# Hymba decoder block on one core: only tile 0 is projected ahead of its attention, tile 1's projection blocks are spread, and three query blocks stay in SBUF

## The chip, the cores and the metric

The kernel runs on one core of a Trainium2 chip, as one program. The time is the device time in microseconds (us). TensorE (PE) multiplies matrices, VectorE (DVE) and ScalarE (ACT) work on elements, GpSimd (POOL) issues the indirect gathers, SyncE (SP) issues most plain transfers, ScalarE some. All transfers run on the 16 DMA engines of the core. Everything is float32.

## What is computed

One decoder layer over 512 tokens of 1024 channels. The lines that set the work:

```python
h = rms_norm(x); p = h @ W_in          # one projection, columns for both mixers
y_nsa  = nsa(...)    # 8 heads x 64; per head compressed, selected and window attention, ALiBi
y_rwkv = rwkv7(...)  # 8 heads x 64; per-channel decay, delta-rule state; shifts each token by one
x = x + concat(y_nsa, y_rwkv) @ W_out
# PEER, h = rms_norm(x): product keys, 8 heads, the 16 best of 128*128 experts each
s = einsum('bthcd,hckd->bthck', (h @ w_q), sub_keys); s_top, i_top = top_k(s, 16)
best, j = top_k(s_top[0][:, None] + s_top[1][None, :], 16); gates = softmax(best)
act = gelu(einsum('cd,ckd->ck', h, u[experts]))
x = x + einsum('ck,ckd->cd', act * gates, v[experts]); out = rms_norm(x)
```

Compression (part of the attention) needs the keys and values of all 512 tokens: windows of 32 tokens, plus a position term, through a layer of 128 hidden units, gelu, and a second layer. The rest of the projection can be made tile by tile.

## The kernel before

**Tiles.** The tokens form four tiles of 128. Tile t is normalised, projected, goes through attention, recurrence and output projection (`attention(t)`, `recurrence(t)`, `mixed(t)`, in this order `before(t)`, 86 stages in all), and then its 8 PEER heads are worked off. One head of one tile is a unit n (32 units), and a unit has 16 ticks. In a tick GpSimd gathers one row of `peer_u` per token into one of 8 buffers and one row of `peer_v` into one of 8 others (`get_u` L503, `get_v` L514; 512 KB each), VectorE forms a dot product (`dot`, L1834), and TensorE adds weighted rows (`add_rows`, L1012, four rows at a time). All 512 ticks together gather 537 MB.

**The opening.** Ahead of the first tick lies all that tile 0 needs. The projection has 22 blocks (`ORDER`): 14 of 128 channels for the recurrence (`CR + c`), the compressed keys and values (`CKC`, `CVC`), two more key blocks (`CKS`, `CKW`) and four of queries (`CQ`). Each takes a weight block of 512 KB from `w_ch` through a ring of three (SP, `load`, L345), and is eight matmuls into one of two PSUM banks (L556), with ScalarE copying it out and VectorE mixing each recurrence row with its shifted self (L1514 to L1518). The blocks cover 256 tokens, tiles 0 and 1; `CKC` and `CVC` cover all 512. Four further products make the token-major values (`w_tok`, L587), the compression's hidden layer is L566, its window additions on VectorE L1482. What tile 1 needs is stored to DRAM (`mixed_rows`, `query_rows`).

**The order.** Each engine has its own program, and all of them interleave the same generators in the same places; a semaphore wait holds an engine's whole queue. `opening` runs 16 of 26 stages of the projection alone, the other ten each with one stage of the recurrence, then attention with the recurrence beside it, then `mixed(0)`. In the ticks, `Ahead` runs the stages of tiles 1 to 3 by the table `AHEAD` (tile 1 in ticks 0 to 94, tile 2 in 96 to 220, tile 3 in 224 to 348), and the function `due_later` runs the later projection: 20 blocks of 256 tokens for tiles 2 and 3 (`LATER`), each two steps of three ticks, so a block every six ticks from tick 4 to 124 (L599 on TensorE; ScalarE copies, stores to DRAM and loads the next weights; VectorE mixes). For every unit SP loads two query blocks with their keys (`wq_sk`, 576 KB each, L413) into two buffers, 64 loads in all, since each tile uses the same 16 blocks again. `queries` is L967.

## Time and profile before

| | |
|---|---|
| runs of the kernel before | 1853.45 us, median of 3 (1852.69 to 1858.8) |
| profiled execution | 1853.95 us, span 1852.2 us |
| TensorE, VectorE, ScalarE, GpSimd busy | 1278.0, 1144.5, 486.2, 987.6 us |
| granted TensorE clock, mean | 0.801 of full speed |
| moved by DMA | 635.33 MB, mean 343 GB/s |
| first use of a gathered row | 276.75 us |

The profile divides the span into 40 slices; a digit is the busy share in tenths:

```
PE   6999876876898687758866787588754444444333
DVE  3334327666765668488766775877666666666650
DMA  5430238899989999999999999999999999999996
```

TensorE's busy time counts from the start of an instruction to a modelled end, so a wait inside a run of matmuls can look like work. The chain of waits is the sequence of work and waits that ended last, followed back from the end. A float32 matmul has two records.

### The profile page before, as it was taken

Reading aid. Unit: us, or ns where it says so; the run is one execution under the profiler, and the core shown is the slowest. Engines: PE = TensorE matmul, PEld = TensorE weight load, DVE = VectorE, ACT = ScalarE, POOL = GpSimd, SP = SyncE. Lnnn points to the kernel's source line nnn. Section 1 sums busy time; section 2 is a strip of 40 time slices with the busy share of each in tenths; the row PEclk is TensorE's granted clock in tenths of the full one; section 3 lists DMA queues with packets and bytes.
Section 4 is the critical chain, followed back from the end, with each engine's and each line's share of the span. In section 5 each row is a group of like instructions: output and inputs, shape, how many; then the busy total and the mean of one; then the engine's idle time right before and its main releaser. Section 6 shows DMA issues by size and latency. Waiting matters only on the chain.

```text
span 1852.2 us, 22134 instructions
## 1 busy us (share of the span) xinstructions
PE 1278.0 (69%) x7318; PEld 794.6 (43%) x7318; DVE 1144.5 (62%) x3184; ACT 486.2 (26%) x1554; POOL 987.6 (53%) x1075
## 2 busy tenths in 40 slices
PE   6999876876898687758866787588754444444333
PEld 5888644554674454436632344266322112212000
DVE  3334327666765668488766775877666666666650
ACT  1134412443112335422122454331121111111001
POOL 3000003564534567567656666666567666666773
PEclk9999876897988888779876797798877776666667
DMA  5430238899989999999999999999999999999996
GB/s 210 137 117 1 101 113 297 314 411 336 351 301 381 391 391 409 392 380 409 380 413 409 409 409 409 368 380 385 413 409 409 409 409 390 409 409 409 405 409 237
DMA packets 176000, 635.33 MB, mean 343 GB/s; under 512 B 20240, under 2 KB 26384, under 8 KB 174480
## 3 DMA queue, kind: packets, MB, share of 16 engines
q0 software_dynamic: 147456, 536.94, 74.1%
q1 hardware_dynamic: 18560, 79.73, 11.4%
q10 hardware_dynamic: 9872, 17.26, 2.6%
q8 instruction: 60, 0.98, 0.2%
q14 instruction: 52, 0.43, 0.1%
HBM read 626.11 MB, written 5.64 MB: 341 GB/s over the span
## 4 chain that ended last, share of the span: by engine, by line
PE 42%; DMA 21%; DVE 17%; POOL 9%; issue 7%; ACT 3%; ACTq 0%; SPq 0%; POOLq 0%; DVEq 0%
DMA sb<-in_peer_v,sb 13%; PE ps L1012 8%; DVE sb L1834 8%; DMA sb<-in_peer_u,sb 7%; PE ps L967 6%; PE ps L717 5%; POOL sb L514 4%; PE ps L556 4%; POOL sb L503 4%; PE ps L599 4%; PE ps L625 2%; PE ps L930 2%; PE ps L654 1%; PE ps L709 1%; PE ps L975 1%
## 5 line engine op out<-in xcount | busy, mean ns | idle before, releaser
L503 POOL DMA_INDIRECT sb<-in_peer_u,sb x512 | 486.3, 950 | 459.2 <-DVE sb L1819 252.8
L1834 DVE CUSTOM_DVE_ANT_0 sb<-sb,ps 128x1024 f32<-128x1024 f32 x512 | 619.8, 1214 | 165.6 <-DMA sb<-in_peer_u,sb 164.4
L514 POOL DMA_INDIRECT sb<-in_peer_v,sb x512 | 485.7, 949 | 385.9 <-PE ps L1012 238.4
L1012 PE MATMUL ps<-sb 128*32 128x512 f32 x2048 | 355.8, 827 | 353.7 <-DMA sb<-in_peer_v,sb 353.7
L1012 PEld LDWEIGHTS ps<-sb 128*32 128x32 f32 x2048 | 72.6, 135 | 539.8 <-issue 536.4
L967 PE MATMUL ps<-sb 128*128 128x128 f32 x1024 | 158.4, 323 | 26.4 <-ACT sb L1370 20.4
L967 PEld LDWEIGHTS ps<-sb 128*128 128x128 f32 x1024 | 151.2, 236 | 36.5 <-issue 36.0
L717 PE MATMUL ps<-sb 128*128 128x128 f32 (+1 forms) x960 | 126.1, 288 | 1.7 <-DVE sb L1593 1.2
L717 PEld LDWEIGHTS ps<-sb 128*128 128x128 f32 x960 | 118.6, 202 | 15.4 <-issue 11.6
L1378 ACT ACTIVATE sb<-sb 128x32 f32<-128x32 f32 x512 | 112.8, 307 | 1.6 <-issue 0.6
L1563 DVE CUSTOM_DVE_ANT_0 sb<-ps,sb 128x32 f32<-128x32 f32 (+4 forms) x96 | 37.0, 385 | 101.1 <-PE ps L625 61.2
L625 PE MATMUL ps<-sb 64*128 64x32 f32 (+4 forms) x192 | 74.1, 470 | 23.3 <-DVE sb L1563 23.0
L556 PE MATMUL ps<-sb 128*128 128x256 f32 x384 | 87.5, 387 | 2.1 <-DVE sb L1467 1.7
L1184 ACT COPY sb<-ps 128x512 f32<-128x512 f32 x76 | 44.4, 586 | 165.2 <-PE ps L677 56.2
L599 PE MATMUL ps<-sb 128*128 128x256 f32 x320 | 81.8, 413 | 2.6 <-ACT sb L1163 1.7
L556 PEld LDWEIGHTS ps<-sb 128*128 128x128 f32 x384 | 73.6, 194 | 14.4 <-issue 2.3
L599 PEld LDWEIGHTS ps<-sb 128*128 128x128 f32 x320 | 65.0, 208 | 18.1 <-issue 8.4
L930 PE MATMUL ps<-sb 128*128 128x512 f32 x128 | 65.5, 654 | 5.7 <-DMA sb<-in_w_out 4.8
L1593 DVE TENSOR_TENSOR sb<-ps,sb 128x512 f32<-128x512 f32 x56 | 36.6, 685 | 45.9 <-PE ps L717 26.3
L1163 ACT COPY sb<-ps 32x128 f32<-32x128 f32 (+4 forms) x96 | 34.9, 364 | 105.9 <-PE ps L637 85.0
L1751 DVE MAX8 sb<-sb 128x8 f32<-128x128 f32 x64 | 15.5, 283 | 72.3 <-ACT sb L1353 72.3
L1598 DVE TENSOR_TENSOR sb<-ps,sb 128x512 f32<-128x512 f32 x56 | 37.9, 688 | 34.1 <-PE ps L717 32.9
(254 smaller groups left out, 1632.1 us busy)
## 6 DMA issues: line engine op xcount, KB each, us to landing
sb<-in_wq_sk SPq DMA_DIRECT2D x64, 576.0 KB, 7.8
sb<-in_w_out SPq DMA_DIRECT2D x8, 2048.0 KB, 11.3
sb<-in_w_ch SPq DMA_DIRECT2D x22, 512.0 KB, 4.3
sb<-in_w_ch ACTq DMA_DIRECT2D x20, 512.0 KB
sb<-in_peer_u,sb POOLq DMA_INDIRECT x512, 8.9
sb<-in_peer_v,sb POOLq DMA_INDIRECT x512, 8.8
sb<-in_x SPq DMA_DIRECT2D x8, 512.0 KB, 8.1
sb<-mixed_rows SPq DMA_DIRECT2D x3, 896.0 KB, 9.3
```

What stands on the lines that cost most here:

```text
L503: pool.indirect_dma_start(u_ring[:, s, :], None, K.peer_u, bass.IndirectOffsetOnAxis(ap=idx[:, n % 4, j:j + 1], axis=0)).then_inc(u_in[s], 16)
L514: pool.indirect_dma_start(v_ring[:, s, :], None, K.peer_v, bass.IndirectOffsetOnAxis(ap=idxT[:, n % 4, g:g + 1], axis=0)).then_inc(v_in[s] ...
L556: mm = pe.matmul(ps[:, b, at:at + HALF], ring[:, i % 3, c, :], hT[:, c, :], start=(c == 0), stop=(c == DC - 1))
L599: mm = pe.matmul(ps[:, b, 0:HALF], ring2[:, j % 2, c, :], hT_b[:, c, :], start=(c == 0), stop=(c == DC - 1))
L625: pe.matmul(ps[:, BS, 0:width(t, br)], B.q[half, pair, :], keys_, start=True, stop=True).then_inc(score_out, 1)
L717: mm = pe.matmul(ps[:, BANK[f"{name}{g}"], c * n:(c + 1) * n], lhs[:, c, :], r_[:, c, :], start=True, stop=True)
L930: mm = pe.matmul(ps[:, B5 + half, :], yT[:, c, :], w_out[:, c, half * 512:(half + 1) * 512], start=(c == 0), stop=(c == DC - 1))
L967: mm = pe.matmul(ps[:, 4, s * P:(s + 1) * P], wq[:, s, c, :], h2T[:, c, :], start=(c == 0), stop=(c == DC - 1))
L1012: mm = pe.matmul(ps[32 * j:32 * j + 32, half, :], block[:, n % 2, 4 * j + q, :], v_ring[:, p % RING, half * 512:(half + 1) * 512], start=F ...
L1184: Ar.done(copy(dst, bank(BANK[name])), name)
L1378: b = f(block[:, n % 2, g, :], place[:, g % 4, :], ACT.Copy, scale=wT[:, g:g + 1])
L1834: ttr(out=u_ring[:, s, :], in0=u_ring[:, s, :], in1=flat(ps[:, 2:4, :]), scale=1.0, scalar=0.0, op0=mul, op1=add, accum_out=z[:, n % 2, j: ...
```

## The change

Six things, in the order of the program.

1. The 22 blocks of the opening cover 128 tokens, tile 0, except `CKC` and `CVC`, which still cover 512 in three pieces. The recurrence's blocks come first (14), and the first one waits for tile 0 alone. Tiles 1 to 3 are normalised after blocks 4, 7 and 10 (`normed`, `scaled`), in the queues of VectorE and ScalarE, and transposed after block 13. ScalarE issues the compression's weights behind block 5.
2. The transposed rows of tile 1 stay in SBUF (`hT_late`), those of tiles 2 and 3 go to DRAM (`turned_rows`, 1 MB) and come back in unit 5.
3. The recurrence starts after 14 blocks, beside the other eight. Hidden layer and token-major products follow, the last three of these among the attention steps.
4. `LATER` has 40 entries: 20 blocks for tile 1 (128 tokens) and 20 for tiles 2 and 3 (256). The first 17 (`EARLY`) run in the opening, one in every second attention step, in bank 4; the other three of tile 1 in ticks 0 to 5; the 20 of tiles 2 and 3 in ticks 58 to 138, one in every four ticks.
5. `AHEAD` begins with tick 6 (tile 1) and tick 100 (tile 2). The output projection of tile 0 has its own weights buffer and banks 2 and 3, and begins beside the last two recurrence stages.
6. `KEPT`: the second block of heads 5, 6 and 7 is loaded for tile 1 and kept for tiles 2 and 3: 58 loads of query blocks where there were 64.

```diff
-    LATER = [CKS, CKW, CQ, CQ + 1, CQ + 2, CQ + 3] + [CR + c for c in (12, 13, 4, 5, 6, 7, 8, 9, 10, 11, 0, 1, 2, 3)]
+    AGAIN = [CKS, CKW, CQ, CQ + 1, CQ + 2, CQ + 3] + ORDER[:NRW]
+    LATER = [(1, c) for c in AGAIN] + [(2, c) for c in AGAIN]
+    DUPS, QS, EARLY = 2, 4, 17
+    KEPT = [(5, 1), (6, 1), (7, 1)]
...
-    AHEAD = [(0, 94), (96, 220), (224, 348)]
+    AHEAD = [(6, 94), (100, 220), (224, 348)]
     def due_later(n, tick):
-        return min(max((16 * n + tick - 4) // 3 + 1, 0), 2 * len(LATER))
+        at = 16 * n + tick
+        return min(max(at + 1, 0) + 2 * EARLY, 2 * len(AGAIN)) + min(max((at - 58) // 2 + 1, 0), 2 * len(AGAIN))
...
-        for _ in range(FRONT):
+        for _ in range(NRW):
             next(project)
-        for _ in project:
+        for _ in range(FRONT - NRW):
+            next(project)
             next(recurrence)
-        for _ in attention:
-            next(recurrence, None)
+        for k_ in range(LAST + 1):
+            if lead == 0 and 1 <= k_ <= 2 * EARLY:
+                later_half.step()
+            next(attention)
+            if k_ % 3 < 2:
+                next(recurrence, None)
+            if k_ % 8 == 4:
+                next(project, None)
+            if lead == 1 and 1 <= k_ <= 2 * EARLY or lead == 2 and k_ < 2 * EARLY:
+                later_half.step()
         for _ in recurrence:
-            pass
+            next(mixed)
...
+                parts = ((hT_0, 0, P), (hT_1, P, P), (hT_23, HALF, HALF)) if chunk in (CKC, CVC) else ((hT_0, 0, P),)
+                if i == 5:
+                    compression_in()
+                if i in (4, 7, 10):
+                    scaled((i - 1) // 3)
+                    if i in (4, 7, 10):
+                        normed((i - 1) // 3)
+                    if i == NCH - 1:
+                        windows()
```

TensorE at the program's start, before (L539 transposes of the normalised rows, L556 projection blocks, L566 hidden layer, L684 and L691 the recurrence's first products and head sums):

```order
L539 MATMUL ps<-sb 128x128 x16
L556 MATMUL ps<-sb 128x256 x32
L539 MATMUL ps<-sb 128x128 x16
L556 MATMUL ps<-sb 128x256 x72
L566 MATMUL ps<-sb 128x64 x32
L556 MATMUL ps<-sb 128x256 x24
L573 MATMUL ps<-sb 128x64
L576 MATMUL ps<-sb 32x64 x2
L556 MATMUL ps<-sb 128x256 x32
L684 MATMUL ps<-sb 128x128 x8
L691 MATMUL ps<-sb 8x128 x4
L556 MATMUL ps<-sb 128x256 x8
```

And after, at the same place (L573 transposes, L589 blocks, L730 and L737 the recurrence's first products and head sums, L745 the widening that follows them, L723 a transpose of four matrices):

```order
L573 MATMUL ps<-sb 128x128 x8
L589 MATMUL ps<-sb 128x128 x112
L573 MATMUL ps<-sb 128x128 x16
L730 MATMUL ps<-sb 128x128 x8
L737 MATMUL ps<-sb 8x128 x4
L573 MATMUL ps<-sb 128x128 x8
L745 MATMUL ps<-sb 128x128 x4
L589 MATMUL ps<-sb 128x128 x16
L589 MATMUL ps<-sb 128x256 x8
L723 MATMUL ps<-sb 128x128 x4
```

The recurrence's first products stood behind 20 groups of eight matmuls over 256 tokens and now stand behind 14 of 128; between head sums and widening there stood a block, and now eight transposes.

TensorE among the attention steps of tile 0, before (L717 products of the recurrence, L625 the scores of one branch of one head):

```order
L717 MATMUL ps<-sb 128x128 x8
L625 MATMUL ps<-sb 128x128
L717 MATMUL ps<-sb 128x128 x8
L625 MATMUL ps<-sb 128x32
L717 MATMUL ps<-sb 128x128 x8
```

And after (L763 products of the recurrence, L671 scores, L646 a block of tile 1, L621 a token-major product):

```order
L763 MATMUL ps<-sb 128x128 x8
L671 MATMUL ps<-sb 128x128
L646 MATMUL ps<-sb 128x128 x8
L671 MATMUL ps<-sb 128x32
L763 MATMUL ps<-sb 128x128 x8
L671 MATMUL ps<-sb 128x128
L763 MATMUL ps<-sb 128x128 x8
L621 MATMUL ps<-sb 128x280 x8
L646 MATMUL ps<-sb 128x128 x8
```

A block of eight matmuls has come between every second pair of steps, and recurrence products are left out of every third step.

VectorE ahead of the attention of tile 0, after (L1679 a mask of the recurrence over two matrices, L1567 the window additions, L1740 an addition that follows the masks, L1571 to L1577 the gelu):

```order
L1733 TENSOR_TENSOR sb<-sb 128x256
L1679 TENSOR_TENSOR sb<-ps,sb 128x512 x2
L1567 TENSOR_TENSOR sb<-sb 64x8x31 x16
L1679 TENSOR_TENSOR sb<-ps,sb 128x512 x2
L1740 TENSOR_TENSOR sb<-sb 128x512 x2
L1571 COPY sb<-ps 128x128
```

Before, the same additions stood between two blocks of the projection:

```order
L1518 SCALAR_TENSOR_TENSOR sb<-sb 128x128
L1482 TENSOR_TENSOR sb<-sb 64x8x31 x16
L1514 TENSOR_TENSOR sb<-sb 128x256
```

The window additions have moved from among the blocks to between two masks of the recurrence.

## Rows read from the trace of the kernel before

**Rows 1.** windows, opening: engines' busy us (records), then TensorE clock, DMA share, GB/s.

```profile
150.00:200.00 50.00, 50.00 (x340) 41.41 (x339) 19.13 (x72) 22.10 (x82) 0.00 (x0) 0.90 0.01 1
```

**Rows 2.** chain of waits among tile 0's attention steps: start us, us, what.

```profile
142.13 2.02 PE ps L717 x16
144.15 0.42 PE ps L625 x2
```

**Rows 3.** windows of the gather part, columns as in rows 1.

```profile
272.00:340.00 68.00, 47.05 (x174) 33.48 (x172) 45.27 (x167) 20.46 (x73) 30.82 (x33) 0.66 0.86 303
340.00:468.00 128.00, 101.68 (x614) 66.70 (x614) 83.80 (x234) 51.80 (x173) 67.41 (x71) 0.87 0.93 348
468.00:606.00 138.00, 122.27 (x751) 85.22 (x749) 87.35 (x225) 25.58 (x81) 68.35 (x74) 0.89 0.91 350
606.00:737.00 131.00, 104.17 (x564) 61.67 (x564) 98.19 (x314) 57.33 (x190) 84.17 (x90) 0.87 1.01 396
...
1300.00:1800.00 500.00, 229.76 (x1192) 97.81 (x1192) 319.64 (x835) 70.11 (x259) 338.78 (x360) 0.70 1.02 407
```

**Rows 4.** windows of line L1834 (dot product) alone, two records a tick.

```profile
272.00:340.00 68.00, 23.24 (x38) 0.66 0.86 303
340.00:468.00 128.00, 44.83 (x74) 0.87 0.93 348
468.00:606.00 138.00, 43.72 (x75) 0.89 0.91 350
606.00:737.00 131.00, 56.15 (x93) 0.87 1.01 396
```

**Rows 5.** chain of waits by line: 272 to 468, 468 to 606 us.

```profile
by line: PE ps L599 12.5%; PE ps L1012 9.3%; PE ps L967 8.3%; issue 7.6%; DMA sb<-in_peer_v,sb 7.5%; DVE sb L1834 6.7%; DMA sb<-in_peer_u,sb 6.7%; PE ps L625 5.3%; PE ps L717 4.0%; PE ps L637 1.8%; PE ps L709 1.6%; DVE sb L1563 1.5%; POOL s
...
by line: PE ps L599 16.8%; PE ps L717 13.2%; PE ps L930 10.3%; PE ps L1012 9.0%; PE ps L967 6.8%; DVE sb L1834 5.7%; PE ps L844 3.5%; PE ps L843 3.3%; issue 2.6%; PE ps L898 2.1%; PE ps L900 2.1%; PE ps L699 1.5%; DVE sb L1593 1.4%; PE ps L
```

**Rows 6.** windows of line L599 (later projection) alone.

```profile
272.00:468.00 196.00, 36.70 (x144) 29.18 (x144) 0.80 0.90 332
468.00:606.00 138.00, 23.92 (x96) 19.20 (x96) 0.89 0.91 350
606.00:737.00 131.00, 21.15 (x80) 16.65 (x80) 0.87 1.01 396
```

**Rows 7.** timeline: start us, us, engine, line, tiles, idle before and releaser.

```profile
7.74 1.94 PE L539 MATMUL ps<-sb 128*128 128x128 f32 x8 [7.74 <-ACT sb L1398]
...
15.60 0.69 DVE L1467 TENSOR_TENSOR sb<-ps,sb 128x512 f32<-128x512 f32 x1 [0.16 <-PE ps L539]
...
16.43 9.50 PE L556 MATMUL ps<-sb 128*128 128x256 f32 x32 [0.87 <-DVE sb L1467]
...
232.52 15.82 PE L930 MATMUL ps<-sb 128*128 128x512 f32 x32 [0.88 <-ACT sb L1168]
```

**Rows 8.** TensorE by line, 0 to 256 us: busy us, mean ns, idle before.

```profile
L556 PE MATMUL ps<-sb 128*128 128x256 f32 x384 | 87.5, 387 | 2.1 <-DVE sb L1467 1.7 <-ACT sb L1071 0.5
...
L539 PE MATMUL ps<-sb 128*128 128x128 f32 x32 | 6.2, 353 | 14.3 <-ACT sb L1398 7.7 <-DVE sb L1467 4.3 <-DMA sb<-in_w_ch 2.2
```

**Rows 9.** timeline of ScalarE DMA issues, first and last of eleven.

```profile
20.02 0.40 ACTq L1400 DMA_DIRECT2D sb<-in_pe_k  x1
...
25.34 0.45 ACTq L1408 DMA_DIRECT2D sb<-in_w_tok  x1
```

**Rows 10.** chain of waits: the block after the head sums.

```profile
105.53 3.67 PE ps L556 x16
```

**Rows 11.** VectorE groups by line, 55 to 75 us: the window additions.

```profile
L1482 DVE TENSOR_TENSOR sb<-sb 64x248 f32<-64x248 f32 x16 | 8.1, 564 | 0.1
```

**Rows 12.** DMA issues: tiles, queue, count, KB each, median us to landing.

```profile
sb<-in_wq_sk SPq DMA_DIRECT2D x64, 576.0 KB, 7.8
...
mixed_rows<-sb ACTq DMA_DIRECT2D x14, 128.0 KB, 6.9
```

**Rows 13.** chain of waits at tick 2: a query block at the low clock.

```profile
294.06 3.71 PE ps L967 x16
```

More of the change, by code:

```diff
@@ L290, in flow, with kept_at, wq_loads @@
     G = Steps(sem("gelu_step"), ["sq", "poly", "arg", "sum_inv", "gate", "half", "wt", "by_row"])
+    def kept_at(n, s):
+        return KEPT.index((n % NH, s)) if n >= NH and (n % NH, s) in KEPT else None
+    def wq_loads(n, s):
+        return sum(kept_at(i, s) is None for i in range(n + 1))
     def width(t, br):
@@ L1018, in _ @@
             pe.wait_ge(const_set, K.n_ident)
-            turned(0, 4)
-            opening(project(), attention(0), recurrence(0), mixed(0))
+            turned(0, 2)
+            ahead = Ahead((stage for t in range(1, NT) for stage in before(t)), due)
+            later_half = Ahead(project_later(ahead), due_later)
+            opening(project(), attention(0), recurrence(0), mixed(0), later_half, 2)
             pe.wait_ge(tables, 9)
@@ L1407, in _ @@
             act.dma_start(K.lg, K.lora_g).then_inc(lora_in, 16)
-            act.dma_start(wtok.rearrange("p c n -> p (c n)"), K.w_tok).then_inc(wtok_in, 16)
+            scaled(0)
             act.wait_ge(edge_set, 1)
-            opening(project(), attention(0), recurrence(0), mixed(0))
+            ahead = Ahead((stage for t in range(1, NT) for stage in before(t)), due)
+            later_half = Ahead(project_later(), due_later)
+            opening(project(), attention(0), recurrence(0), mixed(0), later_half, 0)
             act.wait_ge(tables, 9)
@@ L1419, in _ @@
             exps(0)
-            ahead = Ahead((stage for t in range(1, NT) for stage in before(t)), due)
-            later_half = Ahead(project_later(), due_later)
             for n in range(N + 2):
@@ L1520, in project @@
[L1520 to L1527 removed]
+                    dve.wait_ge(gate_tanh, t + 1)
+                    g = K.tok[:, t, GL:NTOK]
@@ L1893, in _ @@
             set_tables()
-            opening(project(), attention(0), recurrence(0), mixed(0))
+            ahead = Ahead((stage for t in range(1, NT) for stage in before(t)), due)
+            later_half = Ahead(project_later(), due_later)
+            opening(project(), attention(0), recurrence(0), mixed(0), later_half, 1)
             for part in range(5):
```

485 lines of the change are left out of this document (260 added, 225 removed).

## The prediction

> **What bounds the kernel now.** I read the busy windows first. The program has two unlike parts. In the opening, up to about 272 us, TensorE is the limit: in 150 to 200 us it is busy 50.00 of 50.00 us, VectorE and ScalarE are under half and the DMA engines rest [rows 1]. The chain of waits says the same: through the attention steps it runs from matmul to matmul, 1.98 us of recurrence blocks and 0.42 us of a score matmul in turn, with nobody else between [rows 2]. From 272 us on come 512 ticks of gathers. From 1300 to 1800 us they move 407 GB/s at a DMA share of 1.02 with TensorE under half busy: there the bytes set the time [rows 3]. Between, the limit is mixed. From 272 to 468 us the DMA runs at 303 and 348 GB/s, from 468 to 606 at 350 with TensorE busy 122.27 of 138 us, and from 606 to 737 at 396 with TensorE busy 104.17 of 131 [rows 3]. Two records of the dot product stand for one tick, so these stretches end at ticks 56, 94 and 140: 38 + 74, + 75, + 93 records [rows 4]. That is why I cut there: the change thins the first stretch and thickens the second and third.
>
> The last view is the chain by line. The blocks of the later projection (L599) take 12.5% of it from 272 to 468 us (24.5 us) and 16.8% from 468 to 606 (23.2) [rows 5], while their whole busy time there is 36.70 and 23.92 us, and 21.15 in the stretch behind [rows 6]. In the second stretch nearly each block is on the path, in the first two thirds of them.
>
> **The opening, term by term, up to the end of the output projection of tile 0 (now 232.52 + 15.82 = 248.3 us [rows 7]).**
> Start: the first block needs tile 0 alone. Its transposes stand at 7.74 to 9.68 us, a scaling takes 0.69 us, so the first block can go at about 10.7 us (an estimate from these rows) where it now goes at 16.43 [rows 7]: -5.7 us.
> TensorE's work: today 24 half-width groups are 384 records, 87.5 us [rows 8]. After, 20 blocks of 128 columns stand in front, two of 512 columns, and 17 more of tile 1 between attention steps. A group of 16 records of 128x128 costs 1.98 us [rows 2], and one of 256 columns 87.5 / 24 = 3.65. The sum is 37 x 1.98 + 2 x (2 x 1.98 + 3.65) = 88.5 us: +1. So the blocks are not removed but moved, and the place to which they go, between the attention steps, has no idle TensorE to hide them in. Attention starts some 30 us sooner and takes as much longer.
> Waits that go: 2.2 us inside the first 32 records (9.50 - 2 x 3.65 [rows 7, 8]) and the 2.2 us that the later transposes waited for a load [rows 8], with 0.6 for small ones: -5.
> Waits that come: the normalisation of tiles 1 to 3 now lies in the blocks' own queue on VectorE and ScalarE, and ScalarE issues the compression weights behind the sixth block (today the stretch of issues takes 20.02 to 25.79 us, of which eight of eleven issues, some 3.9 us, stand among the blocks [rows 9]); two banks cover 2 x 1.98 us of it, so I take +6 for the four places. Between the sum over heads and its widening TensorE has a block of 3.67 us today and no idle [rows 10]; after, it has 8 transposes: +3. The window additions, 16 of about 0.56 us, 8.1 us in all [rows 11], now stand on VectorE between the two masks of the recurrence, for which TensorE waits: +5. The small gelu of the compression has no block beside it any more: +2. At the end the output projection goes beside the last recurrence steps: -3.
> Sum of the opening: -5.7 + 1 - 5 + 6 + 3 + 5 + 2 - 3 = +3 us, with -8 if the waits hide and +14 if ScalarE, which gains a copy and two DMA issues per block, falls behind.
>
> **Ticks 0 to 58.** Nine blocks of 256 columns go (144 records [rows 6]), three of 128 columns come. TensorE's relief is 36.7 - 6 = 31 us, the DMA's is six blocks of 512 KB, 3.1 MB, at 409 GB/s 7.7 us. The two rates of 303 and 348 GB/s are (1 - 303/409) x 68 = 18 us and (1 - 348/409) x 128 = 19 us of idle DMA [rows 3]; the first of them is the ramp, where the routing of head 0 on VectorE is alone. At most the 24.5 us on the chain go [rows 5], at least the 6 or so of bytes. I take -17, what the bytes give and half of the idle after the ramp.
> **Ticks 58 to 94.** A block every 4 ticks instead of every 6: nine for six, three more at 23.92 / 6 = 4 us, with TensorE at 89% and each block on the chain [rows 3, 5, 6]: +11, from +3 to +18. The 1 MB that brings the transposed rows back hides in a DMA that idles there.
> **Ticks 94 to 138.** Eleven blocks for five: TensorE +25 us on 104 of 131, and 3.1 MB more on a DMA at 396 GB/s: 7.7 us is the floor and 25 the ceiling; I take +10, nearer to the floor, since TensorE has 27 us of room.
> **Late.** Three of 16 query blocks stay in SBUF for tiles 2 and 3: six loads of 576 KB [rows 12], 3.5 MB, in a stretch that bytes bound at 407 GB/s: -9 us. Nothing else can fill that bound, so I hold this for the surest term (0 at worst, if the gathers had slack there).
> **Sum:** 3 - 17 + 11 + 10 - 9 = -2 us on a profiled execution of 1853.95 us with a span of 1852.2: 1852 us. That execution lies at the median of the runs (1853.45), so nothing has to be shifted.
>
> A store of mixed rows lands 6.9 us after its issue [rows 12], and VectorE waits for it before the next row; with two ticks of about 3 us between steps instead of three, VectorE may stand for 1 us in each of 14 rows. I cost that at nothing, since eight gathers are in flight.
>
> **Rivals.**
> 1. Slower: the thick stretch. The nine additional blocks of ticks 58 to 138 (three and six) fall on the path at their full 3.99 us, since on the chain of today they do [rows 5, 6], 36 us, against 21 in my sum; ticks 0 to 58 give only 14, because there the chain goes on through VectorE and the gathers. 3 - 14 + 36 - 9 = +16: 1869 us. For it speaks TensorE at 89% in the second stretch. It decides from about 7 of the nine blocks on the path. Against it: in the third the DMA has its own bound, and a wait can't be paid twice.
> 2. Faster: the opening's new waits hide, and TensorE was the only brake of ticks 0 to 58. Opening -6, then -24.5 [rows 5], +5, +8, -9: -27, 1827 us. For it: 37 us of idle DMA up to 468 us [rows 3]. Against it: half of that is the ramp, and the waits named above have a place and a size.
> 3. The clock. In 150 to 200 us, with TensorE fully busy, the granted clock is 0.90 [rows 1]; in 272 to 340 us, where TensorE is busy 47 of 68 us, it is 0.66 [rows 3, 13], and the same query block of 16 records takes 3.71 us instead of 1.98 [rows 2, 13]. If the front, where blocks now wait for loads and for ScalarE, falls to the lower of the two levels (1.2 GHz), its 14 blocks cost 14 x 1.73 = 24 us more: 1876 us. Against it: where TensorE waits for ScalarE's issues today, at 16.43 us, its 32 records take 9.50 us, 2.2 more than two groups of 3.65, so the gap is in them and the records were not halved in speed [rows 7].
> The Trainium skill, "TensorE: Matmul & The Clock Gate", Part 1, says that the default state is throttled and that activity releases it; by that rule thinning TensorE's work in ticks 0 to 58 also slows what is left there, which would take a part of the -17 back. By the row of 0.66 the trace agrees that a less busy TensorE is granted less.
> That the change does not do what it says, that is, that no time is won in the opening because attention has no free TensorE, is part of my forecast.
>
> **How the numbers follow.** My forecast of no change to speak of has 0.46, rival 1 has 0.20, rival 2 has 0.28, rival 3 has 0.06. A measurement of this kernel can tell 0.3%, 5.6 us, from no change. Within the forecast's own range of 1840 to 1863 I put 0.12 faster, 0.24 the same and 0.10 slower; rival 2 adds to faster, rivals 1 and 3 to slower: 0.40 faster, 0.24 the same, 0.36 slower. The range for all, 1831 to 1874, reaches close to rival 2 and past rival 1.
>
> **What would show it.** In the profile after: the first block at about 11 us; attention of tile 0 starting near 110 us and the output projection of tile 0 ending between 240 and 262; TensorE busy throughout the attention steps with the moved blocks in the chain of waits; idle of TensorE ahead of the hidden layer of the compression, released by VectorE's window additions. In the loop: tick 58 of the gathers 12 to 22 us sooner against the first gather, the ticks from 58 to 138 some 20 us longer together, and the last 500 us at the same 407 GB/s with 3.5 MB less. I am wrong if the opening ends 15 us sooner (then ticks of TensorE's busy time were not work), or if ticks 58 to 138 take no longer (then the chain showed blocks as path that had slack).

## The result, and the profile after

The changed kernel takes 1895.41 us (median of 4 runs, 1889.65 to 1897.55) against 1856.12 us for the kernel before beside it (4 runs, 1852.69 to 1861.2). The ratio is 1.0205, with a 95% interval of 1.0168 to 1.0241: slower by 2%, some 39 us. The forecast was 1852 us, the range ended at 1874.

The profiled execution of after is 1897.55 us long, with a span of 1895.8: 43.6 us over that of before. I cut both spans at the first score matmul, at the first matmul of tile 0's output projection, at the first dot product with a gathered row, and at the dot products of ticks 58, 94, 138 and 336.

| stretch | before, us | after, us | difference | forecast |
|---|---|---|---|---|
| start to the first score | 139.5 | 129.9 | -9.6 | |
| to the output projection of tile 0 | 93.0 | 133.4 | +40.4 | |
| to the first dot product | 44.3 | 44.9 | +0.6 | opening +3 in all, is +31.4 |
| ticks 0 to 58 | 196.7 | 179.9 | -16.8 | -17 |
| ticks 58 to 94 | 138.2 | 147.3 | +9.1 | +11 |
| ticks 94 to 138 | 125.0 | 155.3 | +30.3 | +10 |
| ticks 138 to 336 | 593.8 | 588.1 | -5.7 | |
| ticks 336 to 511 | 477.1 | 471.6 | -5.5 | late -9 in all, is -11.2 |
| tail | 44.7 | 45.4 | +0.7 | |

Two terms missed: the opening by 28 us, ticks 94 to 138 by 20.

**The front of the opening.** What TensorE waited for up to the first score (engine, line and its releaser: us in total, times, longest):

```profile
PE ps L589 <- DMA sb<-in_w_ch: 12.9, 5, 7.3
PE ps L573 <- POOL sb L480: 8.1, 1, 8.1
PE ps L745 <- DVE sb L1694: 2.8, 1, 2.8
PE ps L790 <- ACT sb L1279: 2.5, 1, 2.5
PE ps L609 <- DVE sb L1567: 2.3, 1, 2.3
PE ps L628 <- DVE sb L1608: 1.7, 1, 1.7
PE ps L589 <- ACT sb L1136: 1.1, 1, 1.1
```

L589 is the projection block. It waits 12.9 us for weight loads; in the kernel before L556 waits 2.1 us, none of it for a load, and only 2.2 us at the transposes are put down to one [rows 8]. The chain of waits shows where the longest comes from (start us, us, what):

```profile
79.35 0.21 ACT sb L1318
79.56 0.16 ACT sb L1130
79.73 0.31 SPq L385
80.04 0.04 issue
80.08 0.59 SPq L385
...
84.61 0.59 SPq L422
85.20 0.04 issue
85.24 0.44 SPq L423
85.68 0.04 issue
85.72 1.17 SPq L424
86.89 0.04 issue
86.94 9.31 DMA sb<-in_w_ch
96.24 0.04 issue
96.29 1.86 PE ps L589 x7
```

ScalarE has kept a block at 79.7 us. Then SyncE issues, one after the other, eight copies of the compressed keys and values from SBUF to SBUF (L385, about 0.6 us each), the 1 MB store of the transposed rows (L422), and the loads of x and the gain (L423, L424). Only then, 7.2 us later, does the next weight load go out, and it lands 9.31 us after its issue, beside those bytes. The median of the 22 loads of this line is 4.5 us.

**Among the attention steps.** The chain of waits again, from 205 to 230 us:

```profile
207.67 1.78 PE ps L646 x16
...
213.69 0.33 ACTq L1202
214.03 0.03 issue
214.06 10.30 DMA sb<-in_w_ch
224.37 0.04 issue
224.41 3.78 PE ps L646 x16
```

L646 is the later projection. A load of 512 KB lands in 10.30 us, beside the 4 MB of output weights, which in the kernel before fall where no block is loaded. TensorE itself stands idle for 4.8 us of them, and the block behind the wait takes 3.78 us where its sister at 207.67 us took 1.78. The window of that block shows the granted clock, 0.50, the lower level (1.2 GHz):

```profile
224.00:228.50 4.50, 4.09 (x18) 3.76 (x19) 0.51 (x3) 0.79 (x6) 0.00 (x0) 0.50 0.36 124
```

(Columns of a window: from and to, length, busy us and records of PE, PEld, DVE, ACT, POOL, then granted TensorE clock, DMA share, GB/s.)

**The ticks.** Windows of the three stretches and, below, of line L646 alone:

```profile
308.00:488.00 180.00, 117.33 (x648) 73.27 (x648) 131.07 (x413) 68.17 (x234) 97.48 (x104) 0.73 0.92 348
488.00:635.00 147.00, 126.58 (x802) 90.97 (x802) 86.56 (x221) 28.76 (x84) 69.17 (x74) 0.93 0.94 362
635.00:791.00 156.00, 131.41 (x667) 80.62 (x668) 98.22 (x306) 56.14 (x194) 82.85 (x88) 0.87 0.93 356
```

```profile
308.00:488.00 180.00, 5.71 (x32) 5.40 (x32) 0.73 0.92 348
488.00:635.00 147.00, 35.62 (x144) 28.77 (x144) 0.93 0.94 362
635.00:791.00 156.00, 48.08 (x176) 37.78 (x176) 0.87 0.93 356
```

The eleven blocks of the third stretch take 48.08 us, 4.37 each; before, five took 21.15 [rows 6]. The DMA, which ran at 396 GB/s and a share of 1.01 [rows 3], now runs at 356 and 0.93: the bytes no longer bound it. The chain by line in 635 to 791 us says what does:

```profile
by line: PE ps L646 26.7%; PE ps L1069 14.0%; PE ps L671 8.2%; DVE sb L1921 8.1%; PE ps L1024 7.5%; issue 6.1%; PE ps L700 3.5%; DVE sb L1649 2.7%; POOL sb L548 2.4%; POOL sb L537 2.4%; PE ps L683 1.9%; DVE sb L1624 1.7%; DVE sb L1626 1.5%;
```

26.7% of 156 us are 41.7 of the 48.08 us that the blocks are busy. Most of it is on the path.

### The profile page after: what moved, and what is told of

It reads as the page before. It is cut to its first block, busy times and chain, and to the rows that moved or that the text cites. A ratio compares the mean times of both kernels' runs of the same rounds, so it can differ in the third digit from the quotient of the medians.

```text
span 1895.8 us, 22998 instructions
## 1 busy us (share of the span) xinstructions
PE 1291.8 (68%) x7670; PEld 816.5 (43%) x7670; DVE 1148.3 (61%) x3201; ACT 494.0 (26%) x1603; POOL 983.2 (52%) x1075
## 3 DMA queue, kind: packets, MB, share of 16 engines
q1 hardware_dynamic: 17264, 76.84, 10.6%
q8 instruction: 63, 1.03, 0.2%
## 4 chain that ended last, share of the span: by engine, by line
PE 41%; DMA 21%; DVE 16%; POOL 11%; issue 7%; ACT 4%; SPq 0%; ACTq 0%; POOLq 0%; DVEq 0%
DMA sb<-in_peer_v,sb 14%; PE ps L1069 8%; DVE sb L1921 7%; PE ps L646 6%; POOL sb L548 5%; PE ps L1024 5%; POOL sb L537 5%; PE ps L763 5%; DMA sb<-in_peer_u,sb 4%; PE ps L671 2%; PE ps L589 2%; DMA sb<-in_w_ch 2%; PE ps L977 2%; PE ps L700 1%; PE ps L755 1%
## 5 line engine op out<-in xcount | busy, mean ns | idle before, releaser
L1024 PE MATMUL ps<-sb 128*128 128x128 f32 x1024 | 147.9, 309 | 23.6 <-ACT sb L1456 18.8
L1024 PEld LDWEIGHTS ps<-sb 128*128 128x128 f32 x1024 | 141.1, 222 | 33.4 <-issue 33.0
L646 PE MATMUL ps<-sb 128*128 128x128 f32 (+1 forms) x640 | 129.1, 361 | 8.4 <-DMA sb<-in_w_ch 4.8
L763 PE MATMUL ps<-sb 128*128 128x128 f32 (+1 forms) x960 | 128.2, 292 | 1.9 <-DVE sb L1684 1.3
L763 PEld LDWEIGHTS ps<-sb 128*128 128x128 f32 x960 | 120.5, 204 | 17.6 <-issue 13.8
L646 PEld LDWEIGHTS ps<-sb 128*128 128x128 f32 x640 | 109.0, 213 | 27.6 <-issue 11.6
L1649 DVE CUSTOM_DVE_ANT_0 sb<-ps,sb 128x32 f32<-128x32 f32 (+4 forms) x96 | 37.4, 389 | 118.2 <-PE ps L671 84.7
L671 PE MATMUL ps<-sb 64*128 64x32 f32 (+4 forms) x192 | 78.9, 496 | 42.0 <-DVE sb L1649 30.0
L1679 DVE TENSOR_TENSOR sb<-ps,sb 128x512 f32<-128x512 f32 x56 | 36.8, 689 | 74.5 <-PE ps L755 50.6
L589 PE MATMUL ps<-sb 128*128 128x128 f32 (+1 forms) x416 | 61.1, 313 | 14.9 <-DMA sb<-in_w_ch 12.9
L671 PEld LDWEIGHTS ps<-sb 64*128 64x128 f32 x192 | 34.1, 222 | 76.9 <-DVE sb L1649 43.4
L589 PEld LDWEIGHTS ps<-sb 128*128 128x128 f32 x416 | 58.0, 218 | 18.4 <-DMA sb<-in_w_ch 15.2
L1444 ACT ACTIVATE sb<-sb 128x16 f32<-128x16 f32 x32 | 9.9, 308 | 201.9 <-DVE sb L1885 188.2
L1233 ACT ACTIVATE sb<-sb 128x32 f32<-128x32 f32 (+4 forms) x96 | 46.0, 479 | 53.7 <-DVE sb L1639 35.5
```

The costliest lines, as they stand in the source:

```text
L589: mm = pe.matmul(ps[:, b, at:at + w], ring[:, i % 3, c, :], hT[:, c, :], start=(c == 0), stop=(c == DC - 1))
L646: mm = pe.matmul(ps[:, b, 0:w], ring2[:, j % 2, c, :], hT_late[:, c, 0:w], start=(c == 0), stop=(c == DC - 1))
L671: pe.matmul(ps[:, BS, 0:width(t, br)], B.q[half, pair, :], keys_, start=True, stop=True).then_inc(score_out, 1)
L763: mm = pe.matmul(ps[:, BANK[f"{name}{g}"], c * n:(c + 1) * n], lhs[:, c, :], r_[:, c, :], start=True, stop=True)
L1024: mm = pe.matmul(ps[:, 4, s * P:(s + 1) * P], wq_of(n, s)[:, c, :], h2T[:, c, :], start=(c == 0), stop=(c == DC - 1))
L1233: f(at, at, ACT.Exp, bias=B.nmax[:, b, br:br + 1], accum_out=B.total[:, b, br:br + 1]).then_inc(prob_kept, 1)
```

## The experiments

All times of stretches below are from one profiled execution each; e4, e5, e6, e9, e12 and e13, which leave out work and so compute something else, were executed once. Executions of one kernel differ by up to 16 us (1879.99 to 1896.04 in e2), so a difference of a few microseconds in one stretch says little unless several kernels show it.

### e1: SyncE's queue in another order

```diff
-                if ORDER[i] == CKS:
-                    sp.wait_ge(chunk_kept, i)
-                    doubled(src, kv, src_in)
-                    sp.dma_start(K.h_dram, ...); sp.dma_start(x1, ...); sp.dma_start(g_ffn, ...)
+                if ORDER[i] in (CKC, CVC):
+                    sp.wait_ge(chunk_kept, i + 1)
+                    doubled(src, kv, src_in, (ORDER[i] - CKC,))
...
+            sp.dma_start(K.h_dram, ...); sp.dma_start(x1, ...); sp.dma_start(g_ffn, ...)
             sp.wait_ge(late_stored, 16)
```

> The changed kernel, with one thing moved: the eight copies of the compressed keys and values that SyncE issues start four at a time right behind their own block (CKC, CVC), and the store of the transposed rows and the loads of x and g_ffn go behind the last weight load. Theory A (SyncE's queue): in the changed kernel's chain the SyncE issues from 79.7 to 86.9 us hold back the weight load for block 19; TensorE then waits 7.3 us and runs the next groups at half clock (3.78 us for 16 records instead of 1.98). Attention of tile 0 starts at 129.9 us there; here near 116 us, the first dot product near 295 us instead of 308.2, and the time falls by 11 to 15 us to about 1882. Rival B (it only moves the wait): the window additions on VectorE, which stand between two masks, become what TensorE waits for, and less than 5 us are won.

Measured: 1885.41 us (4 runs, 1884.75 to 1891.82), ratio to before 1.0176 (1.0150 to 1.0202), against 1.0205 for after. The first score comes at 120.8 us instead of 129.9, the first dot product at 300.4 instead of 308.2. In the waits up to the first score the loads shrink from 12.9 us to 5.1:

```profile
PE ps L589 <- DMA sb<-in_w_ch: 5.1, 4, 4.0
PE ps L589 <- ACT sb L1136: 3.3, 2, 2.7
```

SyncE's queue is a cause of the opening's loss, worth 8 to 9 us in these two executions (theory A, at 7.8 us of its 13). The ratios differ by 0.3% only, about 5 us, and their intervals overlap; the traces, and e8 below, carry the claim.

### e7: the loads moved apart

```diff
-                    if i == 5: compression_in()          # all of ScalarE's issues
+                    compression_in(i)                    # at blocks 5, 8, 11, 12
...
                     ins.then_inc(kept2, 1)
+                    if j + 2 < len(LATER): load_later(j + 2)   # was behind the stores
...
             for half in range(2):
+                if half == 1: sp.wait_ge(out2, EARLY - 1)
                 sp.dma_start(w_out_near[:, 4 * half:4 * half + 4, :] ...)
```

> The kernel after with its loads moved apart: ScalarE issues the compression weights after the copies of blocks 5, 8, 11 and 12 instead of all after block 5; the weight load of a later block is issued right after the copy of the one two ahead, not after the stores; the second half of the output weights of tile 0 waits until 16 of the 17 early blocks are multiplied. Theory A (the opening is longer by 31 us in part through weight loads that land 7 to 12 us after their issue beside other loads): the first dot comes 5 to 12 us sooner, the time falls by 5 to 12 us to 1884 to 1890. Rival (the waits only change their names, since TensorE is at its lower clock and its own work sets the opening): within 3 us. Ticks 0 to 511 stay within 4 us.

Measured: 1883.03 us (4 runs, 1881.78 to 1883.88), ratio 1.0146 (1.0117 to 1.0175). First score 125.1, output projection 251.4, first dot product 297.5 us: 10.8 us sooner, as theory A had it, 4.8 in front and 7.1 in the attention steps (and 1.1 longer behind them). There TensorE waits for no load of the blocks any more. In front 4.0 of the 4.8 us are won ahead of the transposes of tiles 1 to 3, which start at 44.73 us instead of 48.75. The load behind SyncE's queue is still in the chain, as it has to be, and the front's waits for loads sum to 12.2 us (12.9 in after):

```profile
81.87 9.19 DMA sb<-in_w_ch
```

So e1 and e7 take away different waits.

### e2: the blocks of tiles 2 and 3 spread thinly

```diff
-        ... + min(max((at - 58) // 2 + 1, 0), 2 * len(AGAIN))
+        ... + min(max((at - 12) // 3 + 1, 0), 2 * len(AGAIN))
```

> The changed kernel, with the 20 blocks of tiles 2 and 3 spread over ticks 12 to 132 (a block every six ticks) instead of ticks 58 to 138 (every four); the transposed rows come back in unit 3. Measured between dot products, the changed kernel took 179.9, 147.3 and 155.3 us for ticks 0 to 58, 58 to 94 and 94 to 138, the kernel before 196.7, 138.2 and 125.0. Theory A (density: a block costs its full TensorE time plus a wait of VectorE on the same tick whenever it comes more often than every six ticks): the three stretches go to about 193, 140 and 128, together 461 instead of 482.5, and the time falls by 18 to 22 us to about 1875. Rival B (work is conserved on the path): what the second and third stretch win, the first gives back, the sum stays within 6 us of 482.

Measured: 1888.58 us (4 runs, 1879.99 to 1896.04), ratio 1.0195 (1.0167 to 1.0223), which can't be told from after, and between what the two theories had for the stretches. The profiled execution was the fastest of the four: its ticks 0 to 58, 58 to 94 and 94 to 138 take 199.9, 136.0 and 132.2 us, together 468.1 against 482.5. To see past that I set side by side all kernels with full matmuls between the expert work: ticks 0 to 336 take 1070.6 (after), 1066.0 (e1), 1068.6 (e4), 1064.5 (e7), 1068.4 (e10) with the dense table, 1053.2 (e2), 1060.7 (e8), 1060.9 (e12) and 1065.6 (e13) with the thin one, on average 1067.6 and 1060.1. By these averages the density is worth about 7 us of the loop, not 14; the two groups just overlap (1064.5 and 1065.6), so the size is uncertain.

### e8: the three together

The edits of e1, e7 and e2 in one kernel.

> The kernel after with three things together: the loads moved apart as in the run before this one, the doubling of the compressed keys and values and the side loads moved in SyncE's order as in e1 (worth 7.8 us to the first dot), and the blocks of tiles 2 and 3 spread evenly over ticks 12 to 70 of the loop at one per 6 ticks as in e2 (worth 14.4 us in ticks 0 to 138, if the opening is not held up). If the three add: opening -13 to -19, loop -12 to -17, so 1862 to 1872. If they overlap (the same low-clock time is filled by whatever is left): 1874 to 1882. Over 1885: one of them undoes another.

Measured: 1870.12 us (4 runs, 1865.58 to 1871.14), ratio 1.0079 (1.0050 to 1.0108). First score 115.2, output projection 241.5, first dot product 286.5 us: the opening is 21.7 us shorter than after's, a little more than e1 and e7 summed (18.6), and ticks 0 to 138 are 10.0 shorter, where 12 to 17 were expected of the loop. 25 of the 39 us of loss are gone, without any change in what is computed or how it is tiled.

### e4 and e12: the early blocks without their matmuls

This edit alone in after is e4; e12 has it on top of e8.

```diff
-                    for c in range(DC):
+                    cs = 1 if j < EARLY else DC
+                    for c in range(cs):
                         mm = pe.matmul(ps[:, b, 0:w], ring2[:, j % 2, c, :], hT_late[:, c, 0:w], ...)
```

> The changed kernel with the 17 blocks of tile 1 between the attention steps cut to one matmul of eight (two records of 16), loads, copies and stores as they were; tile 1's projection is thereby wrong. Theory A (TensorE is full during attention): attention to output projection, 129.9 to 263.3 us in the changed kernel, shortens by 17 x 1.98 x 7/8 = 29 us, and with it the time. Rival B (the matmuls fill time in which TensorE waited, and ScalarE's copies and issues set the pace): less than 10 us.

Measured in after (e4, one execution; tile 1's projection lacks 7/8 of its products): 1887.52 us; first score to output projection 121.9 us instead of 133.4, so -11.5, between the two theories. One load of the blocks was in its waits with 6.0 us, so I repeated it on e8.

> The kernel of e8, with the 17 early blocks of tile 1 between the attention steps multiplied in 1 of 8 steps (about 31 of their 36 us of TensorE work left out); their loads, copies, mixing and stores stay. e4 did this in the kernel after and took 11.5 us from the stretch from the first score to the output projection, with a weight load of 11.8 us among its waits; here the loads lie apart. Theory A (TensorE's own work sets that stretch, 126.3 us in e8): it falls by 24 to 32, to 94 to 102 us, about the 93.0 of the kernel before. Theory B (the blocks' copies, stores and loads set it too): it falls by less than 16, to over 110.

Measured (e12, one execution): 1860.73 us; the stretch takes 117.6 us instead of 126.3, and 4.6 us of this reach the first dot product, which comes at 281.9 instead of 286.5. Windows of the stretch in e8 and in e12, columns as above, each followed by the early blocks' line alone (PE and PEld busy):

```profile
115.00:241.00 126.00, 120.47 (x860) 100.00 (x859) 36.89 (x136) 42.10 (x172) 0.00 (x0) 0.96 0.36 124
115.00:241.00 126.00, 35.94 (x272) 33.52 (x272) 0.96 0.36 124
```

```profile
117.00:235.00 118.00, 106.99 (x627) 83.25 (x625) 37.12 (x136) 41.55 (x172) 0.00 (x0) 0.83 0.39 133
117.00:235.00 118.00, 8.55 (x34) 5.96 (x34) 0.83 0.39 133
```

A quarter of the matmul records is gone, and with them 27.4 us of the early blocks' busy time. But the granted clock fell from 0.96 to 0.83, and everything else on TensorE, 84.5 us in e8, is busy 98.4 us in e12, so that the busy time fell by 13.5 us only. Theory A is refuted, and the time is in the range of theory B, though not for B's reason, as e13 shows; leaving the early blocks' TensorE work out of this place gives back 9 us.

### e13: their loads cut as well

On top of e12:

```diff
+                cs = 1 if j < EARLY else DC
-                act.dma_start(ring2[:, j % 2, :, :] ...)
+                act.dma_start(ring2[:, j % 2, 0:cs, :] ...)
```

> The kernel of e12 (all three moves; the 17 early blocks of tile 1 multiplied in 1 of 8 steps), with their weight loads cut to 1 of 8 parts too, so 7/8 of 8.9 MB are gone from the stretch between the first score and the output projection. Theory A (loads that collide with the output weights and the score work's own transfers hold this stretch): it falls from the 117.6 us of e12 to 95 to 108. Theory B (nothing in it waits for bytes: at 0.85 of the clock TensorE's other work and the chain through ScalarE and VectorE set it): 114 to 120, and the first dot stays at 279 to 284.

Measured: 1864.27 us (one execution); the stretch takes 114.1 us, the first dot product comes at 279.8. Both lie at the edge of theory B: once the loads lie apart, their bytes hold little, 3.5 us of this stretch at most, which one execution can't tell from nothing.

### e5 and e6: the thick stretches without matmuls, without bytes

e5 is the edit of e4 with `j < len(AGAIN)` for the full eight steps; e6 is the edit of e13 with the same condition.

> The kernel after, with the blocks of tiles 2 and 3 that lie between the expert work (20 of them) multiplied in 1 of their 8 steps: 7/8 of their TensorE work is left out (20 x about 4.0 us x 7/8 = 70 us), all weight loads, copies and stores stay, as do the 6 blocks of tile 1 left at ticks 0 to 5. Theory A (the thick stretches are longer because TensorE has to find the time for the blocks, directly or through VectorE, which waits in line for the block's copy): ticks 58 to 138 fall from 302.6 us to under 265 (the kernel before has 263.2 with blocks of the same number of columns in part of them), the time falls by 35 to 60 us. Theory B (the bytes set it: 5 MB of block weights that cross the expert weights' stream): the stretch stays within 10 us of 302.6. Theory C (both): 275 to 290. Ticks 0 to 58 and everything after tick 138 stay within 4 us.

> The kernel after, in which the 20 blocks of tiles 2 and 3 between the expert work load 1 of 8 parts of their weights (4.6 MB fewer bytes in ticks 58 to 138) and multiply as before with what lies in the buffer. Theory A (TensorE's time and the waits in line set ticks 58 to 138): within 5 us of the 302.6 us after. Theory B (bytes): 4.6 MB at the 356 to 362 GB/s of these stretches are 13 us, so 287 to 292. Nothing else moves by more than 3 us.

Measured, one execution each: e5 1871.45 us, e6 1892.82. Ticks 58 to 138 take 269.3 us in e5 and 302.4 in e6, against 302.6 in after. So e6 bears out its theory A; e5 lies between its theories A (under 265) and C (275 to 290), and its time fell by 24 us where A had 35 to 60. The stretch of ticks 94 to 138, of e5 and then of e6:

```profile
619.00:756.00 137.00, 101.13 (x494) 51.38 (x494) 96.68 (x305) 55.79 (x194) 82.09 (x87) 0.77 1.03 405
```

```profile
634.00:789.00 155.00, 131.22 (x665) 80.44 (x665) 96.71 (x304) 55.67 (x194) 82.57 (x88) 0.87 0.89 326
```

The bytes alone cost nothing here: without them (326 GB/s instead of 356) the stretches get no shorter. Leaving out TensorE's work gives back 33.3 us in the two stretches, but ticks 138 to 336 then take 596.0 us instead of 588.1, where no change was expected, so up to tick 336 it is 25.2 us. When it is gone, the DMA takes over as the bound, with a share of 1.03 at 405 GB/s, and the stretch still takes 137 us, 12 more than in the kernel before: after moves 156 x 356, 55.5 MB in it, before 125 x 396, 49.5. With the bytes cut the stretch still takes 155 us, with the matmuls cut 137: the two bounds don't add.

### e9: the thin blocks without matmuls

The edits of e2 and e5 together.

> The kernel of e2 (20 blocks of tiles 2 and 3 at one per 6 ticks over ticks 12 to 130), with these 20 blocks multiplied in 1 of 8 steps, so 70 us of their TensorE work is left out. In the dense kernel after, the same cut took 34.6 us from ticks 0 to 138. Theory A (the price of a block depends on how dense the blocks lie: dense 1.7 us, spread much less, since a spread block finds idle time of TensorE): ticks 0 to 138 fall from 468.1 us by 10 to 22. Theory B (a block costs the same wherever it lies, and the 14 us between after and e2 are something else): they fall by 30 to 38.

Measured: 1872.99 us (one execution); ticks 0 to 138 take 443.1 us against 468.1 in e2, so -25.0, between the two theories. The dense cut gave 33.0 (482.5 to 449.5; the 34.6 in the expectation is wrong). A block's price is 1.25 us thin and 1.65 dense, of about 4 us of its busy time; but by the spread of executions shown under e2 I would not build on this difference.

### e10: VectorE's part one tick later

```diff
-                    later_half.until(n, tick - 1)
+                    later_half.until(n, tick - (2 if 16 * n + tick > 60 else 1))
```

> The kernel after, in which VectorE takes its part of a later block (the mixing that waits for ScalarE's copy) one tick later from tick 60 of the loop on; TensorE's and ScalarE's parts stay. Theory A (the 39 us that VectorE waits in line for that copy in ticks 58 to 138 hold up the expert work behind it): these ticks fall from 302.6 us by 12 to 30 us, the time to 1866 to 1884. Theory B (VectorE would wait for the same TensorE anyway, only under another name): within 4 us of 302.6. Theory C (the later mixing now holds ScalarE's next copy, and that one TensorE): longer by 3 to 10 us. The opening and ticks 0 to 58 stay within 3 us.

Measured: 1898.41 us (4 runs, 1894.97 to 1902.68), ratio 1.0251 (1.0220 to 1.0282). Ticks 58 to 138 take 298.7 us, 3.9 less, at the edge of theory B; nothing of it reaches the time. What VectorE waited for in ticks 94 to 138, in after and then in e10:

```profile
DVE sb L1624 <- ACT sb L1186: 26.3, 6, 6.6
DVE sb L1649 <- PE ps L671: 16.8, 7, 7.7
DVE sb L1649 <- issue: 12.7, 6, 3.6
```

```profile
DVE sb L1649 <- PE ps L671: 21.6, 8, 7.9
DVE sb L1649 <- issue: 20.9, 6, 9.3
DVE sb L1624 <- ACT sb L1186: 11.1, 3, 4.0
```

The wait for the copy of the block fell from 26.3 to 11.1 us, and the waits of L1649 (which takes up the scores of tile 2's attention) rose by 13.0, of which 4.8 are put down to TensorE and 8.2 to no releaser that the profile shows. Taking away the wait that the table named moved the waiting elsewhere, and the time stayed.

### e3, e11, e14 and e15: what of the change is good

e3 is the kernel before with `KEPT` alone; e11 adds to it VectorE's part of the later blocks one tick later (`tick - 2`); e14 spaces the later blocks at `(at - 4) * 2 // 7`, e15 at `(at - 20) // 3`, both with `KEPT`.

> The kernel before with one part of the change alone: the second query block of heads 5, 6 and 7 loaded for tile 1 and kept. Six loads of 576 KB fewer in a stretch that runs at 407 GB/s. Theory A (bytes bound the late stretch): 8.7 us less, about 1845 against 1853.5 for the kernel before in this run, nearly all of it behind tick 336. Rival B: the time is set by the number of gathers and their latency, not by all bytes, and less than 3 us are won.

> The kernel before with the three kept query blocks (e3: -5.5 us) and with VectorE's part of each later block one tick later over the whole loop. In the kernel before VectorE waits only 4.0 us for ScalarE's copy in ticks 94 to 138, as its blocks lie 3 ticks a stage. If the lag is worth those waits: ticks 0 to 138 shorter than the 463.3 us of e3 by 3 to 8, so 1843 to 1848. If it is worth nothing: 1850 within 2.

> The kernel before with the three kept blocks (e3), and its 20 later blocks of tiles 2 and 3 at one per 7 ticks over ticks 4 to 144 instead of one per 6 over 4 to 124. Theory A (a block costs less the thinner they lie, and least where the stream of expert weights is the bound): ticks 0 to 138 fall from 463 us by 3 to 8 and ticks 138 to 336 stay, so 1843 to 1848. Theory B (a block costs about 1.25 us wherever it lies): the part moved past tick 138 comes back there, 1850 within 2.

> The kernel before with the three kept blocks (e3), and the 20 later blocks at the same density as before but 16 ticks later, over ticks 20 to 140. Theory A (the first ticks, where TensorE is busiest with tile 1's attention, are the dearest place): ticks 0 to 58 fall by 5 or more and the time lies at 1843 to 1848. Theory B (the place within ticks 0 to 138 does not matter): the three stretches sum to 463 within 4, 1850 within 2.

| | time, us (12 runs each) | ratio to before | ticks 0 to 138 | 138 to 336 | 336 to 511 |
|---|---|---|---|---|---|
| e3 | 1850.75 | 0.9970 (0.9955 to 0.9984) | 463.3 | 593.4 | 471.8 |
| e11 | 1846.78 | 0.9972 (0.9954 to 0.9990) | 456.3 | 592.2 | 470.8 |
| e14 | 1852.44 | 0.9981 (0.9966 to 0.9996) | 469.8 | 587.8 | 472.2 |
| e15 | 1853.90 | 0.9989 (0.9974 to 1.0004) | 468.1 | 588.5 | 472.4 |

The kept blocks are worth 0.3% (e3), between its theory A (8.7 us) and rival B (under 3), and the last stretch shows it in all four, 471 to 472 us against 477.1. The medians beside these of the kernel before were 1853.89 for e3, 1853.25 for e11 and 1856.13 for e14 and e15.

Whether the lag adds something stays open. The time of e11 and its 456.3 us for ticks 0 to 138 are what was expected if the lag is worth its waits; but the ratio is that of e3, and the 463.3 us of e3 come from the slowest of its twelve executions (1856.76 us), those of e11 from one of its fast ones (1844.86). The kernel before takes 459.9 there.

The place of the blocks gains nothing that shows. Theory A fails for both in the time. But theory B has only the time nearly right, 1852.44 and 1853.90 us for 1850 within 2, and not the stretches. In e14 ticks 0 to 138 got longer by 6.5 us against e3 and the next stretch shorter by 5.6, the reverse of work that moves behind tick 138. In e15 ticks 0 to 58 fell from 199.1 to 190.5 us, as theory A had it, while ticks 94 to 138 rose from 127.7 to 139.8, and the three sum to 468.1 for 463 within 4. Only ticks 0 to 336 agree, 1056.7, 1057.6 and 1056.6 us in e3, e14 and e15. Against the kernel before, e3 and e11 are faster by some 5 us, e14 by 3 to 4, and e15 can't be told from it.

## Why the prediction was wrong

**Start: right.** The first block was to go at 10.7 us and goes at 10.96.

**TensorE's work in the opening: too small by 10 us.** I took 1.98 us for each group of 16 records. The front's records (L589) and the later blocks among the attention steps (L646) are:

```profile
L589 PE MATMUL ps<-sb 128*128 128x128 f32 (+1 forms) x416 | 61.1, 313 | 14.9 <-DMA sb<-in_w_ch 12.9 <-ACT sb L1136 1.1 <-DVE sb L1551 0.9
L646 PE MATMUL ps<-sb 128*128 128x128 f32 x272 | 37.7, 297 | 4.8 <-DMA sb<-in_w_ch 4.8
```

together 98.8 us where the sum had 88.5; in e8, which has fewer gaps, the same lines take 56.6 and 35.9, so 92.5. Blocks behind a gap ran at the lower clock, 3.78 us instead of 1.98. (The group of 16 that rows 2 shows takes 2.02 us, not 1.98; over 37 groups that is 1.5 us of the 10.) That was rival 3's mechanism, at less than half of its 24 us.

**Waits that come: the step that failed.** I costed them as waits for ScalarE and VectorE in four places, +6, plus 3, 5 and 2 for the sums, the windows and the gelu. Those exist, and are smaller than costed: 2.8 us for the sums (L745), 2.3 for the windows (L609), 1.7 for the gelu (L628), and of the +6 the table shows 1.1 (L589 for ScalarE); 2.5 us of another wait for ScalarE (L790) were not in the sum. What I left out, at nothing and without a reason, are the waits for weight loads: 12.9 us in front and 4.8 among the attention steps. With them attention started at 129.9 us, 9.6 sooner than before, where I had said near 110 and some 30 sooner. I had looked through ScalarE's issues and not through SyncE's, although its queue feeds every block of the front: eleven issues stood ahead of one weight load. And a block of 128 columns is done in 2 us where one of 256 took 3.65, so the ring of three loads is used up in 6 us of TensorE's time instead of 11: its cover against a late load is nearly halved (an estimate from these times; no run changed the ring). e1 takes the front's waits for loads from 12.9 to 5.1 us, e7 takes away the 4.8 among the attention steps, and e8, with both, ends the opening 21.7 us sooner, of the 28.4 by which the sum of the opening was short. Of the other 6.7 us, 4.0 stand in e8 as TensorE's time for the blocks (92.5 us against 88.5 in the sum), and its front still waits 4.8 us for loads; no run takes these away, so what they are worth is not shown. The Trainium skill, "DMA: Bandwidth & Descriptors", "Issuing engines are not separate DMA queues", says that transfers run on the same 16 engines and interleave, whoever issued them; by the 10.30 us of a 512 KB load beside 4 MB of another engine's issue the trace agrees.

**"Attention has no idle TensorE to hide them in": half right.** The early blocks are in the chain, and the stretch grew by 40.4 us, for 37.7 us of L646 and 12.0 of token-major products that moved there (L621, 48 records). But leaving 27 us of their busy time out gives back only 9 (e12), since the clock falls from 0.96 to 0.83 and the rest of TensorE's work takes 14 us longer. Even with 7/8 of the blocks' matmuls and loads left out (e13) the stretch takes 114.1 us, not the 93.0 of before. The token-major products are 12 us of that; what the thinned recurrence and the lower clock are worth in it, no run separates. So the busy time of moved work was not the time that it costs.

**Ticks 0 to 58: right**, -16.8 for -17. The rule that I had weighed against it, of the Trainium skill, "TensorE: Matmul & The Clock Gate", Part 1, shows in the clock, 0.73 over the thinned stretch against 0.80 [rows 6], but took nothing visible from the term. That the term came out to 0.2 us is in part luck: it was taken as the bytes and half of an idle time, and no run tests either part. **Ticks 58 to 94: right**, +9.1 for +11.

**Ticks 94 to 138: mis-sized, the second step that failed.** I took +10, near the floor of the bytes, "since TensorE has 27 us of room"; the ceiling was 25, and it is +30.3. The room was not usable: of the 27 us that busy 104 of 131 us in [rows 3] leaves, 23 are waits for VectorE. And the chain by line for this stretch was the one I had not read (I had read it for the two before [rows 5]). Both views of the kernel before, 606 to 737 us:

```profile
PE ps L625 <- DVE sb L1563: 11.1, 6, 4.0
PE ps L945 <- DVE sb L1734: 7.1, 1, 7.1
PE ps L991 <- DVE sb L1862: 4.7, 2, 4.5
by line: PE ps L599 15.8%; DVE sb L1834 13.8%; DMA sb<-in_peer_v,sb 9.0%; PE ps L625 8.9%; issue 7.4%; PE ps L967 6.9%; POOL sb L503 5.8%; PE ps L1012 5.6%; POOL sb L514 5.0%; DVE sb L1563 3.1%; PE ps L654 1.8%; PE ps L945 1.5%; PE ps L637 
```

15.8% of 131 us are 20.7 of the 21.15 us that the five blocks are busy: here too each block was on the path, idle time of TensorE or not. With 26.7% on the path in after, rival 1's price of the full 3.99 us for each additional block describes the two stretches well: 36 us, against a measured 39.4. Three things belong beside it. The floor was too low, as the stores of the mixed rows move with the blocks: ScalarE's queue moves 6.69 MB in this stretch instead of 2.48, at 396 GB/s 10.6 us and not 7.7. (The 12 us that e5 shows also hold 1.5 MB more of gathered rows.) And the full price is not that of TensorE alone: with 7/8 of the matmuls of all 20 blocks left out, e5 gets back 33.3 us, and then the bytes bound it. And some of the loss is not lost: ticks 138 to 336 are 5.7 us shorter in after, while e3, with the kept blocks alone, has 593.4 there against 593.8. The like is seen in e14 and e15, whose stretch to tick 138 is long and the next one short. The trace of after has a candidate: by tick 138 it has moved 3.2 MB more of gathered rows than before (138.59 against 135.35 MB from the first dot product on) and in the next stretch 2.2 MB less (204.99 against 207.19), which at that stretch's 393 GB/s is 5.6 us. But e8 is as short there, 588.2 us, with 207.35 MB, so what gives it back is not shown.

**Late: near in size by luck.** -11.2 for -9; of this only 5.5 are in the stretch of the kept blocks (5.3 in e3), the other 5.7 are those just told. Six loads of 576 KB at 407 GB/s are 8.7 us; 5.3 to 5.5 came, 0.9 us a load.

So the sum failed by 28 us in the opening (waits for loads taken at nothing, blocks at the lower clock) and by 20 in the third stretch (blocks taken as if they fitted into idle time), and little elsewhere. Those two steps put the time 21 us past the end of the range. The point named as what would prove me wrong (the opening 15 us sooner, or ticks 58 to 138 no longer) lay on the wrong side: I had looked for a gain that I had missed.

## What to carry to other kernels

Before work is cut into smaller blocks, look up for every block what stands ahead of its load in the issuing queue, and compare the ring's cover (blocks in the ring times TensorE's time for one) with the landing time beside the largest transfer near it; a smaller block shortens the cover. Idle time of an engine in a window was no room here, since the chain by line for that same window put the work on the path. And to learn what moved work costs, leave it out where it now stands: in the two places where this was done its busy time was far above the price, as another bound or a lower clock stood close behind it.

## What the hardware showed that I had not expected

- A copy of 64 partitions from SBUF to SBUF takes SyncE's queue 0.59 to 0.62 us to issue. Eight of them are 5 us in which no weight load goes out.
- A load of 512 KB, 4.5 us in the median, took 9.31 and 10.30 us beside transfers of 1 and 4 MB.
- Work of TensorE can be cheap where it keeps the clock up: with 27 us of matmuls left out of a stretch in which it is busy 120.5 of 126 us, the granted clock went from 0.96 (nearly always its upper level, 2.4 GHz) to 0.83, the rest of its work took 14 us more busy time, and the stretch went only from 126.3 to 117.6 us.
- The same matmuls of 128x128 took 1.78 us for 16 records at one moment and 3.78 us 17 us later, at a granted clock of 0.50, after TensorE had stood idle for 4.8 us.
